# Projection groups and the other engines' steps of a two-headed mixer layer put into another planned order

### What is the reference?

```python
h = rms_norm(x, g_pre) * (1.0 + scale) + shift
q, k, v, g_att, x_lru, g_lru = jnp.split(h @ w_in, SPLITS, axis=-1)
q, k = axial_rope(q), axial_rope(k)                  # latent tokens only
...
s = jnp.einsum('bqhmd,bkhmd->bhmqk', qblk, k) * scale
p = jax.nn.softmax(s, axis=-1)
o = jnp.einsum('bhqk,bkhe->bqhe', p[:, :, 0] - lam * p[:, :, 1], v)
att = rms_norm(o, g_subln) * (1.0 - lam_init) * jax.nn.silu(g_att)
...
u = centred_conv(x_lru, conv_w, conv_b)
r = jax.nn.sigmoid(u_blocks @ w_r + b_r); i = jax.nn.sigmoid(u_blocks @ w_i + b_i)
a = jnp.exp(-LRU_C * r * softplus(-lam)); b = jnp.sqrt(1 - a * a) * (i * u)
lru = (linear_scan(a_f, b_f, h0_f, False) + linear_scan(a_b, b_b, h0_b, True)) * jax.nn.silu(g_lru)
out = jnp.concatenate([att, lru], axis=-1) @ w_out
x_new = x + gate * rms_norm(out, g_post)
```

### What does the change do?

Only the five tables change. They hold the same 728 fill groups and the same steps for every engine, in other slots and in another order, some in the other bank. R and I groups stand 14 slots later on the mean, LG groups 23 slots later, X groups 4 slots earlier; 110 slots with two groups become 159, and slots with one group go from 450 to 298. The first output group O0.0 moves from slot 1052 to 1087, the load of its weights from 1018 to 1047. The core of it, around one root step (roots1.2) and around the start of the output projection:

```diff
 PE_ORDER = """
...
-204 C1.8b; 206 PT2.0a; 210 R1.9b; 212 PT2.1a; 216 I1.9b; 217 R1.10a; 219 LG1.1b; 221 I1.10a; 223 Q2.1b; 224 MT1.2a; 225 R1.11b;
...
-1034 Q7.3a MT7.0b; 1052 O0.0a; 1055 O0.1b; 1058 O1.0a; 1060 O1.1b; 1066 O2.0a MT7.1b; 1069 O2.1b; 1072 O3.0a; 1075 O3.1b; 1078 O4.0a;
...
+206 R1.7b PT2.1a; 207 G1.2b; 210 I1.7a X2.7b; 211 R1.8b; 220 Q2.1a; 221 I1.8b; 224 G1.3a C1.8b; 226 MT1.2a; 228 X2.6b X2.5a X2.4b; 230 R1.9a;
...
+1067 G7.4b MT7.1a; 1087 O0.0a; 1088 O0.1b; 1089 O1.0a; 1090 O1.1b; 1091 O2.0a; 1092 O2.1b; 1093 O3.0a; 1094 O3.1b; 1095 O4.0a; 1096 O4.1b;
...
 ACT_ORDER = """
...
-172 I1.4; 174 R1.5; 178 I1.5; 180 roots1.1; 184 R1.6; 192 I1.6; 194 G1.2; 197 R1.7; 199 I1.7; 201 R1.8; 202 LG1.0; 204 I1.8; 206 roots1.2;
...
+224 G1.3; 226 roots1.2; 231 R1.9; 233 I1.9; 235 R1.10; 237 I1.10; 256 R1.11; 258 I1.11; 259 roots1.3; 262 LG1.1; 266 R1.12; 268 I1.12;
...
 POOL_ORDER = """
...
-1005 K7.0 load_cv7.0; 1006 square7.13; 1007 K7.1; 1010 K7.2; 1013 states7.4; 1014 K7.3; 1016 K7.4; 1018 load_wO0.0; 1019 K7.5;
...
+1038 states7.4; 1039 Q7.3; 1047 load_wO0.0; 1053 gate_scale7.0; 1058 gate_scale7.1; 1063 gate_scale7.2 rstd7.1; 1067 gate_scale7.3;
...
```

More of the change, by code:

```diff
@@ L63 @@
[L63 to L66, removed]
@@ L71 @@
[L71 to L74, removed]
@@ L75 @@
[L75 to L78, removed]
@@ new lines @@
+7 C0.7a K0.4b; 8 V0.4a; 9 X0.5b K0.5a; 10 V0.5b; 12 K0.6a C0.6b; 13 V0.6a R0.0b; 14 K0.7a I0.0b; 16 V0.7a X0.4b G0.1a; 18 C0.5b; 19 R0.1a;
+20 Q0.1b I0.1a; 22 R0.2a X0.3b; 23 I0.2a; 26 C0.4b X0.2a; 28 C0.3b X0.1a X0.0b; 32 R0.3a; 38 C0.2b; 40 I0.3a; 43 Q0.2b R0.4a;
+46 MT0.1b I0.4a; 56 C0.1b; 58 G0.2a; 60 C0.0b R0.5a; 63 I0.5b X0.8a; 65 LG0.0a; 67 Q0.3b; 74 X1.7b; 77 Q1.0a PK1.0b PQ1.0a R0.6b;
+80 I0.6a MT0.2b; 81 Q1.1b; 82 R0.7a; 84 PT1.0b I0.7a; 87 R0.8b PT1.1a; 88 I0.8b; 91 X1.6a G0.3b; 93 C0.8a; 110 X1.5a; 112 R0.9b;
@@ new lines @@
+113 Q1.2a I0.9b; 116 R0.10a MT0.3b; 124 K1.0b I0.10a; 127 R0.11b CK1.0a; 128 X1.4a; 129 I0.11b; 130 K1.1a; 131 LG0.1b V1.0a; 132 K1.2a;
+135 R0.12b; 136 C1.7a; 137 I0.12b; 139 V1.1a R0.13b; 140 K1.3a LG0.2b V1.2a I0.13b; 142 K1.4a LG0.3b; 143 C1.6a; 144 K1.5a; 147 G0.4a V1.3b;
+148 R1.0a; 149 I1.0b K1.6a; 150 V1.4b C1.5a; 152 G1.0b K1.7a; 153 R1.1b; 154 V1.5a I1.1b; 156 MT0.4a; 157 R1.2b; 158 V1.6a I1.2b;
+160 X1.3a LG0.4b MT1.0a; 161 V1.7a; 162 C1.4a; 163 X1.2a Q1.3b C1.3a; 166 G1.1b; 169 R1.3a; 172 I1.3b X1.1a; 174 R1.4a C1.2b;
@@ new lines @@
+176 I1.4b X1.0a; 178 R1.5a C1.1b; 179 I1.5a; 182 C1.0b PK2.0a; 184 X1.8b PQ2.0a LG1.0b; 188 Q2.0a MT1.1b; 192 R1.6a; 202 PT2.0b; 203 I1.6a;
+206 R1.7b PT2.1a; 207 G1.2b; 210 I1.7a X2.7b; 211 R1.8b; 220 Q2.1a; 221 I1.8b; 224 G1.3a C1.8b; 226 MT1.2a; 228 X2.6b X2.5a X2.4b; 230 R1.9a;
+233 I1.9b X2.3a; 234 R1.10a; 235 X2.2b; 236 I1.10a; 239 R1.11b; 256 X2.1a; 257 I1.11b; 259 Q2.2a LG1.1b; 261 MT1.3a; 262 C2.7a; 265 R1.12b;
+266 C2.6a; 267 I1.12b; 270 K2.0a LG1.2b; 272 C2.5a R1.13b; 275 I1.13a CK2.0b; 276 K2.1b LG1.3a; 277 V2.0b; 278 K2.2b; 281 G1.4b V2.1a R2.0b;
@@ new lines @@
+283 K2.3a LG1.4b C2.4a; 284 I2.0b V2.2a; 285 R2.1b K2.4a I2.1b; 287 V2.3a R2.2b; 288 K2.5a I2.2b; 290 C2.3a; 291 G2.0b K2.6a; 293 V2.4a;
+295 K2.7b V2.5a MT1.4b; 299 V2.6a V2.7b; 303 C2.2a R2.3b; 306 I2.3b MT2.0a; 308 Q2.3a; 309 R2.4b; 310 X2.0a I2.4b; 311 C2.1a; 313 R2.5b;
+314 C2.0a; 315 I2.5b; 318 X2.8a G2.1b; 320 PK3.0a; 330 PQ3.0a; 332 R2.6b; 334 Q3.0a I2.6b; 337 R2.7a MT2.1b; 348 PT3.0b; 349 I2.7a;
+352 R2.8b X3.7a; 353 I2.8a; 356 X3.6b LG2.0a C2.8b; 358 PT3.1b; 366 Q3.1b; 368 R2.9a; 371 G2.2b; 374 I2.9a X3.5b; 375 R2.10a; 377 MT2.2b;
@@ new lines @@
+450 R3.6b; 451 Q3.3a MT3.0b; 455 I3.6a; 458 X3.8b; 459 R3.7a; 462 I3.7b PK4.0a; 463 R3.8a; 476 PQ4.0b; 477 I3.8a; 480 G3.1b C3.8a;
+481 Q4.0a LG3.0b; 482 X4.7a; 484 MT3.1b; 488 R3.9a; 494 X4.6b; 495 I3.9a; 498 R3.10b X4.5a; 499 I3.10a; 502 PT4.0b R3.11a; 505 I3.11b X4.4a;
+507 LG3.1a; 509 C4.7b; 512 Q4.1b; 514 G3.2b; 517 C4.6a; 518 R3.12b; 521 LG3.2a; 523 MT3.2b; 524 I3.12b; 526 C4.5a; 528 R3.13a PT4.1b;
+529 I3.13a; 532 LG3.3b; 533 X4.3a; 534 C4.4a; 539 X4.2a; 541 R4.0a; 544 LG3.4b; 547 I4.0a X4.1b; 549 G3.3a; 550 C4.3b; 551 Q4.2b R4.1a;
@@ new lines @@
+554 I4.1b X4.0a; 555 R4.2a; 556 MT3.3b; 557 C4.2b; 558 I4.2a; 561 X4.8b G3.4a; 562 K4.0b; 563 C4.1b; 565 R4.3a; 567 CK4.0b; 568 I4.3a;
+569 K4.1b; 570 R4.4a; 571 V4.0b I4.4a; 574 R4.5b C4.0a; 575 K4.2a I4.5b; 577 V4.1a K4.3b V4.2a; 578 G4.0b K4.4a; 579 R4.6b; 581 V4.3a I4.6b;
+583 K4.5a R4.7b; 586 I4.7a V4.4b; 587 R4.8a K4.6b I4.8a; 589 V4.5b MT3.4a; 590 V4.6b K4.7a; 591 LG4.0b V4.7a; 597 Q4.3b R4.9a;
+600 MT4.0b I4.9a; 604 C4.8b; 605 R4.10b; 608 I4.10a PK5.0b; 610 G4.1a; 613 R4.11b X5.7a; 614 I4.11b; 617 LG4.1a; 620 X5.6b; 622 C5.7a PQ5.0b;
@@ new lines @@
+626 R4.12a Q5.0b I4.12a; 629 R4.13a MT4.1b; 640 X5.5b; 641 LG4.2a; 644 I4.13b C5.6a; 646 LG4.3a; 648 X5.4b; 653 C5.5b; 655 G4.2b;
+658 X5.3a LG4.4b; 660 Q5.1a R5.0b; 663 I5.0a C5.4b; 664 MT4.2b; 665 R5.1b X5.2a; 666 I5.1b; 668 PT5.0a R5.2b; 670 C5.3a I5.2b; 673 G4.3a;
+675 PT5.1b; 676 X5.1b; 677 R5.3b; 680 I5.3a C5.2b; 682 R5.4b X5.0a; 683 I5.4a; 686 C5.1b R5.5a; 694 C5.0b; 695 I5.5a; 697 Q5.2b;
+702 MT4.3a G4.4b; 704 X5.8a; 708 K5.0a; 710 R5.6b; 712 CK5.0a; 713 I5.6b; 714 K5.1a; 715 R5.7b; 716 V5.0a I5.7b; 717 K5.2a; 718 R5.8b;
@@ new lines @@
+892 I6.12b MT6.0a; 896 C7.7a; 897 R6.13a; 898 X7.5b I6.13a; 901 LG6.2b C7.6a; 903 LG6.3a X7.4b; 905 G6.1b; 907 C7.5a; 908 LG6.4b;
+911 R7.0a X7.3b; 912 I7.0a; 914 C7.4b; 915 R7.1a; 918 Q7.0b I7.1a; 920 X7.2b R7.2a; 921 MT6.1b; 923 I7.2b C7.3a; 924 PK7.0a; 926 G6.2b;
+927 PQ7.0a; 932 X7.1a; 934 R7.3b; 937 I7.3a C7.2b; 939 R7.4b X7.0a; 940 I7.4a; 943 C7.1b R7.5a; 949 C7.0b; 951 I7.5a; 952 Q7.1b; 958 MT6.2a;
+960 G6.3b PT7.0a; 966 X7.8a; 967 R7.6b; 969 I7.6a; 970 PT7.1b; 971 R7.7a; 973 LG7.0b; 976 I7.7a; 988 Q7.2b R7.8a; 991 I7.8b; 992 MT6.3a;
@@ L117 @@
-51 I0.5; 54 roots0.1; 57 LG0.0; 60 R0.6; 65 I0.6; 68 R0.7; 78 I0.7; 81 R0.8; 84 I0.8; 87 roots0.2; 88 G0.3; 92 R0.9; 94 I0.9; 96 R0.10;
-98 I0.10; 100 R0.11; 101 LG0.1; 103 I0.11; 105 roots0.3; 110 R0.12; 113 I0.12; 116 R0.13 G0.4; 117 I0.13; 119 LG0.2 roots0.4; 121 LG0.3;
-124 R1.0; 128 LG0.4; 138 G1.0; 143 I1.0; 148 R1.1; 149 I1.1; 152 R1.2; 155 I1.2; 157 roots1.0; 163 G1.1; 166 R1.3; 168 I1.3; 170 R1.4;
-172 I1.4; 174 R1.5; 178 I1.5; 180 roots1.1; 184 R1.6; 192 I1.6; 194 G1.2; 197 R1.7; 199 I1.7; 201 R1.8; 202 LG1.0; 204 I1.8; 206 roots1.2;
@@ L121 @@
-211 R1.9; 217 I1.9; 219 R1.10; 220 LG1.1; 223 I1.10; 226 R1.11; 228 I1.11; 230 G1.3 roots1.3; 238 R1.12; 240 LG1.2; 241 I1.12; 243 R1.13;
-244 LG1.3; 246 I1.13; 248 roots1.4; 251 LG1.4; 254 R2.0; 256 G1.4; 266 I2.0; 268 R2.1; 272 I2.1; 274 R2.2; 280 I2.2; 281 roots2.0; 284 G2.0;
-297 R2.3; 301 I2.3; 303 R2.4; 305 I2.4; 308 R2.5; 309 G2.1; 310 I2.5; 312 roots2.1; 315 LG2.0; 318 R2.6; 323 I2.6; 325 R2.7; 327 I2.7;
-329 R2.8; 332 I2.8; 336 roots2.2; 339 G2.2; 342 R2.9; 344 I2.9; 346 R2.10; 347 LG2.1; 348 I2.10; 350 R2.11; 352 I2.11; 355 roots2.3;
@@ L145 @@
-1150 O15.0; 1156 O15.1; 1169 O16.0 O16.1 O17.0 O17.1 O18.0 O18.1 O19.0 O19.1;
+1 G0.0; 14 R0.0; 15 I0.0; 17 G0.1; 20 R0.1 I0.1; 22 R0.2; 24 I0.2; 26 roots0.0; 38 R0.3; 41 I0.3; 44 R0.4; 56 I0.4; 59 G0.2; 61 R0.5;
+63 I0.5; 65 roots0.1; 74 LG0.0; 78 R0.6; 81 I0.6; 83 R0.7; 85 I0.7; 87 R0.8; 89 I0.8; 91 roots0.2; 110 G0.3; 113 R0.9; 114 I0.9; 124 R0.10;
+125 I0.10; 128 R0.11; 130 I0.11; 131 roots0.3; 132 LG0.1; 136 R0.12; 138 I0.12; 140 R0.13 LG0.2; 141 I0.13; 142 roots0.4; 144 LG0.3;
+147 G0.4; 148 R1.0; 149 I1.0; 152 G1.0; 154 R1.1; 155 I1.1; 158 R1.2; 159 I1.2; 160 roots1.0; 162 LG0.4; 166 G1.1; 170 R1.3; 172 I1.3;
@@ new lines @@
+174 R1.4; 176 I1.4; 178 R1.5; 180 I1.5; 182 roots1.1; 184 LG1.0; 202 R1.6; 204 I1.6; 206 R1.7; 208 G1.2; 210 I1.7; 220 R1.8; 222 I1.8;
+224 G1.3; 226 roots1.2; 231 R1.9; 233 I1.9; 235 R1.10; 237 I1.10; 256 R1.11; 258 I1.11; 259 roots1.3; 262 LG1.1; 266 R1.12; 268 I1.12;
+271 LG1.2; 273 R1.13; 275 I1.13; 276 roots1.4; 278 LG1.3; 281 G1.4; 282 R2.0; 283 LG1.4; 284 I2.0; 285 R2.1; 286 I2.1; 288 R2.2; 289 I2.2;
+291 roots2.0; 293 G2.0; 304 R2.3; 308 I2.3; 310 R2.4; 311 I2.4; 314 R2.5; 316 I2.5; 318 roots2.1; 330 G2.1; 333 R2.6; 335 I2.6; 348 R2.7;
@@ new lines @@
+350 I2.7; 352 R2.8; 354 I2.8; 356 roots2.2; 366 LG2.0; 369 R2.9; 372 G2.2; 374 I2.9; 376 R2.10; 378 I2.10; 380 R2.11; 382 I2.11;
+384 roots2.3; 393 LG2.1; 396 R2.12; 399 LG2.2; 402 I2.12; 404 R2.13; 406 I2.13; 409 LG2.3 roots2.4; 416 G2.3; 418 LG2.4; 421 R3.0; 423 I3.0;
+425 R3.1; 426 I3.1; 427 R3.2; 428 I3.2; 429 roots3.0; 431 G2.4; 434 R3.3; 436 I3.3; 438 R3.4; 439 I3.4; 440 G3.0; 441 R3.5; 442 I3.5;
+443 roots3.1; 451 R3.6; 458 I3.6; 460 R3.7; 462 I3.7; 476 R3.8; 478 I3.8; 480 G3.1 roots3.2; 482 LG3.0; 494 R3.9; 496 I3.9; 498 R3.10;
@@ new lines @@
+500 I3.10; 503 R3.11; 505 I3.11; 507 roots3.3; 512 LG3.1; 515 G3.2; 519 R3.12; 522 LG3.2; 526 I3.12; 528 R3.13; 530 I3.13; 532 roots3.4;
+539 LG3.3; 542 R4.0; 545 LG3.4; 547 I4.0; 550 G3.3; 552 R4.1; 554 I4.1; 557 R4.2; 559 I4.2; 561 roots4.0; 563 G3.4; 566 R4.3; 569 I4.3;
```

(86 more changed lines are left out.)

337 lines of the change are left out of this document (119 added, 218 removed).

### What does the profiler show before the change?

One profiled execution on the slowest core, in us unless ns is written; L12 is line 12 of the kernel. 1 busy time (PEld: TensorE's weight loads), 2 busy tenths in 40 slices (PEclk: granted clock), 3 DMA queues, 4 the chain that ended last, 5 costly groups with the idle time before them and its releaser, 6 DMA issues.

```text
span 2203.2 us, 59428 instructions; the slowest of 8 cores (2192.2 to 2203.2 us)
## 1 busy us (share of the span) xinstructions
PE 2004.4 (91%) x21027; PEld 1211.5 (55%) x21304; DVE 1198.9 (54%) x2226; ACT 1615.4 (73%) x1953; POOL 605.3 (27%) x617
## 2 busy tenths in 40 slices
...
GB/s 246 234 171 92 30 42 38 77 57 24 26 55 60 45 33 28 73 48 33 21 76 61 30 24 40 71 57 18 30 78 52 14 26 57 144 145 123 134 103 58
DMA packets 103410, 152.78 MB, mean 69 GB/s; under 512 B 39124, under 2 KB 76116, under 8 KB 102870
## 3 DMA queue, kind: packets, MB, share of 16 engines
...
...
## 4 chain that ended last, share of the span: by engine, by line
PE 75%; ACT 8%; issue 7%; DVE 5%; DMA 4%; POOL 1%; DVEq 0%; POOLq 0%; ACTq 0%; SPq 0%
PE ps_f L956 35%; PE ps_av L956 24%; PE ps_s L956 15%; ACT Et L1171 5%; DMA wa<-w_ada 2%; DMA xt<-xs 1%; ACT L1171 1%; DVE avs L1419 1%; DVE att_b L1459 1%; ACT M L1171 1%; ACT A L1171 1%; DMA xt<-xp 0%; PE ps_f L1088 0%; ACT I L1171 0%; DVE rden L1432 0%
## 5 line engine op out<-in xcount | busy, mean ns | idle before, releaser
L1171 ACT ACTIVATE Et<-ps_s 128x1024 bf16<-128x1024 f32 x1168 | 1145.2, 1034 | 410.3 <-PE ps_s L956 402.5
L956 PE MATMUL ps_av<-vh,Et 128*128 128x129 bf16 x9216 | 728.6, 222 | 13.6 <-DVE avs L1419 13.1
L956 PEld LDWEIGHTS ps_av<-vh,Et 128*128 128x128 bf16 x9216 | 531.3, 98 | 259.7 <-issue 254.9
L956 PE MATMUL ps_s<-qT,kT 64*128 64x256 bf16 x4608 | 455.0, 275 | 57.5 <-ACT Et L1171 43.8
L956 PEld LDWEIGHTS ps_s<-qT,kT 64*128 64x128 bf16 x4608 | 136.0, 94 | 269.5 <-issue 194.8
L888 POOL TENSOR_TENSOR M<-A 128x512 f32<-128x512 f32 x112 | 121.0, 1081 | 355.8 <-ACT A L1171 355.6
L956 PE MATMUL ps_f<-hT,wq 128*128 128x512 bf16 x830 | 202.5, 385 | 11.8 <-DVEq L661 4.5
L956 PE MATMUL ps_f<-wq,hT 128*128 128x128 bf16 (+1 forms) x2304 | 156.7, 226 | 2.4 <-DVE rt L1366 1.0
L956 PEld LDWEIGHTS ps_f<-wq,hT 128*128 128x128 bf16 x2304 | 143.3, 98 | 11.2 <-issue 4.6
L1507 DVE SCALAR_TENSOR_TENSOR I<-I,uf 128x512 f32<-128x512 f32 x112 | 90.4, 807 | 90.5 <-ACT I L1171 90.5
L956 PEld LDWEIGHTS ps_f<-hT,wq 128*128 128x128 bf16 x896 | 83.7, 99 | 96.3 <-issue 16.1
(11 more groups left out here) (149 smaller groups left out, 2415.5 us busy)
## 6 DMA issues: line engine op xcount, KB each, us to landing
...
```

Source lines behind the costliest of these rows:

```text
L956: return e.matmul(out, lhsT=lhsT, rhs=rhs, start=start, stop=stop, skip_group_check=skip)
L1171: return e.activation(out=out, in_=in_, func=func, scale=scale, bias=bias)
```

### What were the times without the change?

| | before |
|---|---|
| median of 3 runs | 2201.55 us (2201.47 to 2230.04) |
| profiled execution | 2204.74 us |
| its span, slowest core | 2203.2 us (cores 2192.2 to 2203.2) |
| TensorE matmul busy | 2004.4 us, 91% |
| ScalarE busy | 1615.4 us, 73% |
| VectorE busy | 1198.9 us, 54% |
| GpSimd busy | 605.3 us, 27% |
| mean granted TensorE clock | 0.978 |
| chain that ended last | TensorE 75%, ScalarE 8%, issue 7%, VectorE 5%, DMA 4% |

### Faster or slower?

Run time stayed within half a per cent, down by 0.34%.

The kernel after takes 2193.89 us (median of 8 runs) against 2201.93 us before (8 runs); the ratio is 0.9966, with a 95% interval of 0.9954 to 0.9978. The profiled execution took 2194.05 us, its span on the slowest core is 2192.5 us.

The account below looks back on a forecast made before the run. TensorE was taken as the bound, with only its idle time to win. The terms summed as 2201.5 - 21 + 6 + 3 = about 2190 us, with a range of 2168 to 2213 us.

Parts of the forecast that it names:

- What bounds the kernel: TensorE, busy for 1647.5 of 1750 us between 200 and 1950 us; reordering can win only its idle time.
- The 102 us of idle time: TensorE's idle time between 200 and 1950 us, forecast as the most that can be won there.
- The exponential waits halve: TensorE's scores waiting for ScalarE's exponentials, 42.9 us in 50 waits, were to halve: minus 21 us.
- more work beside the root blocks: More groups in TensorE's queue near ScalarE's table loads and square roots; one of two reasons for the minus 21 us.
- groups that ScalarE reads set farther apart: Separation of ScalarE's reads, the other reason for halving the exponential waits; shares the minus 21 us.
- Crowding: Two groups share a slot 159 times, not 110; more wait for the bank or vector step ahead: plus 6 us.
- Slots without a group: They rise from about 600 to 680; exponentials set the pace there, 0.94 us each, slightly above TensorE's work: plus 3 us.
- the later output stage: Output projection begins 35 slots later, weights asked 29 later; late weights were part of the opposing case near 2220 us.

### Why was the prediction right, and which term was off?

The main cause of the gain of 8.0 us (2201.93 to 2193.89 us, ratio 0.9966) is that the new plan lays more matmul work beside ScalarE's root blocks. A block is two table loads and up to three square roots, 4.2 us on the mean, in which no exponential is made. On cores whose trace has all matmul records (one before, one after) TensorE's waits at these blocks fall from 25.8 to 13.5 us, the largest saving. Two changes show that the order's lead hangs on them. With the square root left out and a tanh in its place, which needs no table load and cuts the block to 1.6 us, both plans gain and the lead is gone: the old one takes 0.9905 of the kernel before, the new one 0.9924. With 34 groups moved out from under 20 of the blocks, and the order of the groups and all other tables kept, the new plan takes 1.0269. The blocks are needed for the lead but do not make it alone: other waits grew by 16.3 us, more than the 12.3 us saved there, and two smaller savings (6.4 and 5.5 us, below) turn the sum.

- *What bounds the kernel.* The prediction took TensorE as the bound and only its idle time as what can be won. That held: busy time between the first and the last exponential was 1898.5 us before and 1896.9 us after, idle time 78.2 and 70.5 us. The 102 us of idle time that it read between 200 and 1950 us were too many, since the trace of that core lacks matmul records; on core 1, which has them all, it is 74.3 us in the same stretch.
- *The exponential waits halve, minus 21 us.* They went from 40.1 to 21.4 us, minus 18.7: 12.3 at root blocks and 6.4 elsewhere. The prediction gave two reasons, more work beside the root blocks and groups that ScalarE reads set farther apart. The first is shown; the second is not: in ScalarE's table such groups stand 3.4 slots apart on the mean in both plans, and pairs at most two slots apart rose from 173 to 207. What saved the 6.4 us stays open. That part stays when the root blocks are short (14.1 against 7.0 us), where the new plan is not faster, so it does not make the lead alone.
- *Crowding, plus 6 us.* This is the term that was too small. It stood for groups that wait for the bank or the vector step of the group ahead, now that more slots hold two groups. Waits for VectorE's other steps, mostly to empty a bank, rose from 6.9 to 17.6 us, those for the accumulator copy by 2.4 us and those for GpSimd, mostly the rotated keys, by 3.2 us: plus 16.3 us. Against it stands a saving that was not foreseen, minus 5.5 us of waits for the normalised head output that MT transposes. Why it came was not tried. The net is plus 10.8 us.
- *Slots without a group, plus 3 us, and the later output stage.* More slots without a group were to leave TensorE waiting for the exponentials, but away from the root blocks these waits fell by 6.4 us. A late output stage does not show either: from the last exponential to the end core 1 before and core 5 after take the same 48.3 to 48.4 us.
- *The sum.* Minus 18.7 and plus 10.8 give minus 7.9 us, close to the measured 8.0; the forecast was minus 12, to 2190 us, and 2193.89 us lies well inside its range. That it came so close is in part luck: the crowding was 10 us too small, and against it stood the unforeseen 5.5 us and 3 us for slots without a group that did not show. The range, 2168 to 2213 us, would also have held a kernel that did not change.

Cover is not free, which bounds what such a change can bring. When ten groups of the old plan were moved by hand to cover nine root steps, the waits at root blocks fell from 25.8 to 10.4 us, but the time did not (1.0030, interval 0.9994 to 1.0066): the places that the groups came from stalled instead, one of them for 4.17 us at the start of an attention job. The new plan places nearly all groups anew, and there the sum of the waits falls, from 78.2 to 70.5 us of idle time, and not only one kind.
